# Attention of a decoder layer: where the compressed parts of query tiles 4 to 7 stand in the order of work

## The chip, the core and the metric

The kernel is one launch on one core of a Trainium2 chip. The metric is the device time in microseconds. TensorE (PE) does matrix products and turns (transposes), its weight loads are shown apart (PEld), VectorE (DVE) and ScalarE (ACT) do elementwise work and reductions, GpSimd (POOL) adds and SyncE (SP) issues the DMA. Engines run their own instruction lists in order and wait for each other by semaphores.

## What is computed

One layer of a hybrid decoder, for a prompt of 1024 tokens and for a decode step of 8 sequences. The change touches only the prompt's attention, in which each query has four parts: three branches of the sparse group, with 8 heads in 2 key groups, and a latent part with 4 heads.

```python
def prompt_layer(x, c, lw, cw, rel_bias, w_uv, w_out):
    ...
    o_cmp, o_sel = map_query_blocks(
        lambda q, p: nsa_cmp_sel(q, p, kc, vc, c_end, ks_b, vs_b, m_ov, rel_bias), (q_a,), pos)
    ...
    o_win = window_attend(q_a.reshape(B, nb, QBLK, G_A, R_A, HD_A), pos.reshape(nb, QBLK),
                          band(kv_a[:, :, 4]), band(kv_a[:, :, 5]), k_pos, rel_bias).reshape(B, T, G_A, R_A, HD_A)
    ...
    o_lat = map_query_blocks(lambda ql, qr, p: mla_attend(ql, qr, ckv, k_rope, p, pos), (q_lat, q_rope), pos)
    x = merge_out(x, gate, gates, o_cmp, o_sel, o_win, z_a, o_lat, z_b, w_uv, w_out)
```

`o_cmp` attends to 63 compressed keys, `o_sel` to the selected blocks (for the prompt, all keys up to the query), `o_win` to the last 512 keys, `o_lat` to all keys in the latent space. The three sparse branches are gated and added, so their order is free.

## The kernel before

Queries are cut into 8 tiles of 128. For each tile there are four kinds of work: `cmp` (compressed), `win` (local), `sel` (selected) and `mla` (latent). The list `STAGES` gives their order, and from it a planner makes `UNITS`, the steps that all engines run through in the same order. A `cmp` unit has four heads of 64 keys, and a tile has two; a `win` or `sel` unit has two heads, and a tile has four of either; an `mla` unit has two heads, and a tile has two. From tile 4 on a local part is preceded by one unit `old`: the scores of all 8 heads against the oldest of its five key tiles, to which VectorE adds a mask and which it keeps in SBUF (L1848, L1856).

In PSUM the scores have two slots, each a pair of banks, that units take in turn; `sel` and `mla` units of over four key tiles take both. `PREV` holds who had a slot before, and `QK_AT[u]` the units whose scores are issued as soon as unit u's exponentials (or, for `old`, VectorE's copy) free their slot. So TensorE's list for a unit u is: the scores in `QK_AT[u]`, then for each chunk of up to four probability tiles the turn (L1747) and the value products of the chunk two earlier (`AV_LAG`; L1712 for cmp, L1722 for turned local and selected groups, L1725 for the others). Scores are L1678 for cmp, L1687 and L1696 for mla, L1700 for old, win and sel.

VectorE's list for a unit u is: finishes that are due at u's first chunk, the minima (`extremes`: L1878, L1891, L1914, for cmp L1899 and L1903) of the units in `QK_AT[u]`, then copies of turned chunks out of PSUM (L1835) and the finishes due at later chunks. A finish (`dve_finish`; L1964, L1968, L1980 for the sparse branches, L1946 and L1951 for mla) divides a group's result by its sum and multiplies it with the gate. A group is half a tile's heads in one kind. ScalarE computes the exponentials (L1803 for turned groups, L1806 for others) and copies the other chunks (L1821).

Two waits matter for the change. Scores into a slot wait for the exponentials that read it before (`pe_scores`). And the results of a group lie in bank 6 or 7 of PSUM by turns, so the first value products of a group wait until the group two before it is finished:

```python
def values(c):
    wait_copied(pe, c)
    og = UNITS[CHUNKS[c][0]][-1]
    if og >= 2:
        pe.wait_ge(s_fin, og - 1)
    pe_values(pe, c)
```

When a finish is due on VectorE is set by chunk counts, not by when it could run:

```python
FIN_AT = {c: [og for og, g in enumerate(GROUPS) if CH_OF[g[3]][-1] + AV_LAG + (2 if TURNS_BACK[og] else 1) == c]
          for c in range(NCH + 4)}
```

After the attention come the output projection of the prompt and the decode step; both wait for the last finish.

Of the kernel before, what the change touches and what calls it, by code (L numbers as in the profile page):

```python
# [24 lines left out]
NT = SEQ // P  # L25
# [89 lines left out]
def build(nc, x_prompt, x_sample, cache_nsa, cache_mla, state_win, page_table, c_prompt, c_sample,  # L115
# [3 lines left out]
    with ExitStack() as ctx:  # L119
# [1393 lines left out]


        STAGES = [(i, kind) for i in range(4) for kind in ("sel", "win", "cmp", "mla")]
        STAGES += [(i, "cmp") for i in range(4, NT)] + [(i, kind) for i in range(4, NT) for kind in ("win", "sel", "mla")]
        UNITS, GROUPS = [], []
        for i, kind in STAGES:
            k0 = max(0, i - 4) if kind == "win" else 0
# [1544 lines left out]
```

## Time and profile before

| | us |
|---|---|
| median of 3 runs (lowest to highest) | 1113.71 (1111.62 to 1114.09) |
| time of the profiled execution | 1115.21 |
| its span, first to last instruction | 1113.2 |
| TensorE busy | 1075.2 (97%) |
| VectorE busy | 624.6 (56%) |
| ScalarE busy | 362.5 (33%) |

The attention stands between about 390 and 750 us of the span. A busy time counts matrix products to their modelled ends, so the idle times that a row gives in brackets, and the gaps between starts, say more on TensorE than its share. A bracket names who ended the idle time.

### The profile page before, as it was taken

Reading aid. Unit: us, or ns where it says so; the run is one execution under the profiler, and the core shown is the slowest. Engines: PE = TensorE matmul, PEld = TensorE weight load, DVE = VectorE, ACT = ScalarE, POOL = GpSimd, SP = SyncE. Lnnn points to the kernel's source line nnn. Section 1 sums busy time; section 2 is a strip of 40 time slices with the busy share of each in tenths; the row PEclk is TensorE's granted clock in tenths of the full one; section 3 lists DMA queues with packets and bytes.
Section 4 is the critical chain, followed back from the end, with each engine's and each line's share of the span. In section 5 each row is a group of like instructions: output and inputs, shape, how many; then the busy total and the mean of one; then the engine's idle time right before and its main releaser. Section 6 shows DMA issues by size and latency. Waiting matters only on the chain. (4 is left out here: it accounts for less than half of the span.)

```text
span 1113.2 us, 22587 instructions
## 1 busy us (share of the span) xinstructions
PE 1075.2 (97%) x8368; PEld 763.3 (69%) x8368; DVE 624.6 (56%) x1627; ACT 362.5 (33%) x893; POOL 86.5 (8%) x184
## 2 busy tenths in 40 slices
PE   6899999999999999998999999999999999999997
PEld 3455599998886677776776657664544576777775
DVE  0645323463423477769677766742323588888883
ACT  0322001121112475546555555631112133333330
POOL 0210100110000011101101010011000200000000
PEclk9899999999999999999999999999999999999998
DMA  9933270001006240000000000005794467878781
GB/s 355 310 115 94 72 211 2 16 19 72 1 1 122 44 116 2 1 1 2 1 2 1 2 1 2 1 1 119 169 307 152 142 217 262 271 274 275 261 251 51
DMA packets 96612, 120.25 MB, mean 108 GB/s; under 512 B 31569, under 2 KB 65380, under 8 KB 95480
## 3 DMA queue, kind: packets, MB, share of 16 engines
q1 hardware_dynamic: 96504, 118.81, 34.4%
q8 instruction: 68, 1.11, 0.4%
q14 instruction: 40, 0.33, 0.1%
HBM read 104.41 MB, written 14.36 MB: 107 GB/s over the span
## 5 line engine op out<-in xcount | busy, mean ns | idle before, releaser
L549 PE MATMUL PS<-AR 128*128 128x256 f32 (+2 forms) x896 | 219.7, 403 | 0.0
L549 PEld LDWEIGHTS PS<-AR 128*128 128x128 f32 x896 | 167.8, 190 | 45.2 <-issue 6.2
L2090 PE MATMUL PS<-AR 128*128 128x512 f32 x256 | 112.3, 592 | 0.0
L1747 PE MATMUL PS<-CA,AR 128*128 128x128 f32 x704 | 111.4, 282 | 0.8 <-ACT AR L1821 0.8
L963 DVE TENSOR_TENSOR AR<-PS,AR 128x256 f32<-128x256 f32 (+2 forms) x80 | 36.2, 452 | 134.4 <-PE PS L549 134.3
L1747 PEld LDWEIGHTS PS<-CA,AR 128*128 128x128 f32 x704 | 77.0, 143 | 44.6 <-issue 31.7
L1821 ACT ACTIVATE AR<-PS 128x512 f32<-128x512 f32 (+1 forms) x108 | 58.2, 546 | 125.1 <-PE PS L1747 124.5
L1725 PE MATMUL PS<-AR 128*128 128x65 f32 (+1 forms) x688 | 89.3, 271 | 0.0
L2090 PEld LDWEIGHTS PS<-AR 128*128 128x128 f32 x256 | 47.5, 190 | 54.0 <-issue 54.0
L1725 PEld LDWEIGHTS PS<-AR 128*128 128x128 f32 x688 | 84.3, 192 | 0.0
L1806 ACT ACTIVATE AR<-PS,SM_ 128x512 f32<-128x512 f32 (+4 forms) x192 | 76.6, 471 | 15.9 <-DVE SM_ L1914 8.8
L1700 PE MATMUL PS<-AR 64*128 64x512 f32 (+3 forms) x384 | 74.1, 491 | 6.6 <-ACT AR L1803 3.9
L1835 DVE COPY AR<-PS 128x512 f32<-128x512 f32 (+1 forms) x100 | 57.3, 586 | 15.5 <-PE PS L1747 15.1
L1803 ACT ACTIVATE AR<-PS,SM_ 128x512 f32<-128x512 f32 (+2 forms) x80 | 51.5, 655 | 15.4 <-DVE SM_ L1914 15.3
L760 ACT ACTIVATE AR<-PS 128x256 f32<-128x256 f32 (+2 forms) x20 | 8.0, 402 | 139.7 <-PE PS L549 98.6
L1876 DVE TENSOR_REDUCE SM_<-PS 128x1 f32<-128x512 f32 (+1 forms) x48 | 29.9, 664 | 41.8 <-PE PS L1696 30.2
L1722 PE MATMUL PS<-AR 128*64 128x128 f32 x656 | 50.0, 282 | 1.2 <-DVE AR L1980 1.2
L2183 DVE TENSOR_TENSOR AR<-PS,AR 128x512 f32<-128x512 f32 x16 | 11.1, 692 | 71.0 <-PE PS L2090 71.0
L541 PE MATMUL PS<-AR 128*64 128x128 f32 x896 | 49.8, 273 | 0.0
L541 PEld LDWEIGHTS PS<-AR 128*64 128x64 f32 x896 | 48.8, 137 | 1.3 <-issue 1.2
L1992 POOL TENSOR_TENSOR AR<-AR 128x256 f32<-128x256 f32 x32 | 23.3, 727 | 326.3 <-DVE AR L1980 325.7
L1700 PEld LDWEIGHTS PS<-AR 64*128 64x128 f32 x384 | 28.9, 185 | 26.3 <-ACT AR L1803 11.9
(364 smaller groups left out, 1622.9 us busy)
## 6 DMA issues: line engine op xcount, KB each, us to landing
AR<-in_cache_nsa SPq DMA_DIRECT2D x128, 256.0 KB, 5.0
AR<-in_cache_mla SPq DMA_DIRECT2D x128, 96.0 KB, 3.7
AR<-in_x_prompt SPq DMA_DIRECT2D x16, 512.0 KB, 4.6
AR<-in_w_ada SPq DMA_DIRECT2D x3, 2048.0 KB, 11.4
AR<-in_w_in SPq DMA_DIRECT2D x6, 1024.0 KB, 8.4
AR<-in_w_ada SPq DMA_DIRECT2D x8, 512.0 KB, 4.3
AR<-in_w_out SPq DMA_DIRECT2D x4, 1024.0 KB, 10.0
AR<-in_w_out SPq DMA_DIRECT2D x2, 2048.0 KB, 17.5
```

Source lines behind the costliest of these rows:

```text
L541: mm = pe.matmul(bank[64 * h:64 * h + 64, P * r:P * r + P], weights[:, k, h, 64 * r:64 * r + 64], tokens[:, k, :], start=(fresh and r == 0 ...
L549: mm = pe.matmul(bank[:, 0:WIDE[g]], tokens[:, k, :], w, start=(fresh and k == 0), stop=(last and k == 3), skip_group_check=True)
L963: return dve.tensor_tensor(out, src, other, ALU.add)
L1700: mm = pe.matmul(scores(u, gi, o, o + P * n), QT[64 * g:64 * g + 64, r, q], keys[64 * g:64 * g + 64, ks], start=True, stop=True)
L1722: mm = pe.matmul(ob[64 * g:64 * g + 64, P * (r % 2):P * (r % 2) + P], (VS1 if kind == "sel" else VW1)[:, kb, g, 0:64], tile, start=(n == 0 ...
L1725: mm = pe.matmul(out, tile, v, start=(n == 0), stop=(n == nb - 1))
L1747: mm = pe.transpose(PS[:, 4 + c % 2, P * (t - t0):P * (t - t0) + P], tile(u, t), ident)
L1803: act.activation(probs(u, gi, lo, hi), sc, ACT.Exp, bias=NM[:, at, gi:gi + 1], scale=-1.0, accum_out=TOT[og % 4][:, slot:slot + 1]).then_i ...
L1806: act.activation(probs(u, gi, lo, hi), sc, ACT.Exp, bias=NM[:, at, gi:gi + 1], scale=-1.0).then_inc(s_exp, 1)
L1821: evac(act, c, lambda o, i: act.activation(o, i, ACT.Copy), s_evA)
L1835: copy(PTB[:, c % 4, 0:nt, :], PS[:, 4 + c % 2, 0:P * nt].rearrange("p (t q) -> p t q", t=nt)).then_inc(done, 1)
L2090: mm = pe.matmul(PS[0:n, 2 + 2 * (m % 2) + c, :], YTO[m % 2][:, f, 0:n], weights[:, f, 512 * c:512 * c + 512], start=(f == 0), stop=(f == 7))
```

## The change

The order list of tiles 4 to 7. Before, the compressed parts of these four tiles stand in a row (eight units), followed by the local, selected and latent parts tile by tile. After, each tile's compressed part stands straight ahead of its own local part. Tiles 0 to 3 are unchanged.

```diff
         STAGES = [(i, kind) for i in range(4) for kind in ("sel", "win", "cmp", "mla")]
-        STAGES += [(i, "cmp") for i in range(4, NT)] + [(i, kind) for i in range(4, NT) for kind in ("win", "sel", "mla")]
+        STAGES += [(i, kind) for i in range(4, NT) for kind in ("cmp", "win", "sel", "mla")]
```

All that the planner derives from the list (slots, chunks, groups, due places of finishes) follows from it.

## Rows read from the trace of the kernel before

**Rows 1.** The page: busy time of each engine, share of the span, instructions.

```profile
PE 1075.2 (97%) x8368; PEld 763.3 (69%) x8368; DVE 624.6 (56%) x1627; ACT 362.5 (33%) x893; POOL 86.5 (8%) x184
```

**Rows 2.** Stretches: length; busy us (instructions) PE, PEld, DVE, ACT, POOL; clock; DMA.

```profile
510.00:516.30 6.30, 5.49 (x50) 4.69 (x48) 5.72 (x20) 4.86 (x20) 0.00 (x0) 1.00 0.00 0
516.30:526.00 9.70, 6.58 (x41) 3.81 (x42) 9.25 (x31) 6.29 (x23) 0.00 (x0) 1.00 0.01 2
565.70:576.30 10.60, 10.19 (x82) 7.75 (x84) 9.28 (x26) 5.29 (x17) 1.45 (x2) 1.00 0.00 0
```

**Rows 3.** Timeline of TensorE, 505 to 526: start, us, instruction, count [idle before <-releaser].

```profile
505.03 0.61 PE L1678 MATMUL PS<-SM_,AR 128*128 128x128 f32 x4
505.48 0.38 PE L1747 MATMUL PS<-CA,AR 128*128 128x128 f32 x2
...
512.80 0.71 PE L1678 MATMUL PS<-SM_,AR 128*128 128x128 f32 x4 [0.24 <-ACT AR L1806]
...
514.42 1.16 PE L1700 MATMUL PS<-AR 64*128 64x128 f32 x16 [0.24 <-ACT AR L1806]
...
515.79 0.61 PE L1712 MATMUL PS<-SM_,AR 128*128 128x130 f32 x4
516.33 1.13 PE L1700 MATMUL PS<-AR 64*128 64x512 f32 x4
...
521.29 1.13 PE L1700 MATMUL PS<-AR 64*128 64x512 f32 x4 [1.95 <-ACT AR L1803]
...
525.81 0.44 PE L1722 MATMUL PS<-AR 128*64 128x128 f32 x4 [1.17 <-DVE AR L1980]
```

**Rows 4.** Timeline of VectorE in the same stretch.

```profile
518.29 0.68 DVE L1878 TENSOR_REDUCE SM_<-PS 128x2 f32<-128x512 f32 x1
...
522.50 0.68 DVE L1878 TENSOR_REDUCE SM_<-PS 128x2 f32<-128x512 f32 x1
...
524.83 0.18 DVE L1964 RECIPROCAL SM_<-PS 128x4 f32<-128x4 f32 x1
...
525.58 0.68 DVE L1835 COPY AR<-PS 128x512 f32<-128x512 f32 x1
```

**Rows 5.** Timeline of TensorE where tile 5's local part begins.

```profile
565.70 2.02 PE L1700 MATMUL PS<-AR 64*128 64x128 f32 x20
567.65 0.66 PE L1747 MATMUL PS<-CA,AR 128*128 128x128 f32 x4
...
570.14 1.06 PE L1725 MATMUL PS<-AR 128*128 128x129 f32 x8
571.13 1.99 PE L1700 MATMUL PS<-AR 64*128 64x512 f32 x8
...
576.23 0.66 PE L1722 MATMUL PS<-AR 128*64 128x128 f32 x8
```

**Rows 6.** Timeline of TensorE where tile 6's local part begins.

```profile
620.51 2.02 PE L1700 MATMUL PS<-AR 64*128 64x128 f32 x20 [0.67 <-ACT AR L1806]
622.46 0.66 PE L1747 MATMUL PS<-CA,AR 128*128 128x128 f32 x4
...
626.60 1.99 PE L1700 MATMUL PS<-AR 64*128 64x512 f32 x8
...
631.71 0.66 PE L1722 MATMUL PS<-AR 128*64 128x128 f32 x8
```

**Rows 7.** Timeline of TensorE where tile 7's local part begins.

```profile
680.25 2.02 PE L1700 MATMUL PS<-AR 64*128 64x128 f32 x20
682.20 0.66 PE L1747 MATMUL PS<-CA,AR 128*128 128x128 f32 x4
...
687.01 1.99 PE L1700 MATMUL PS<-AR 64*128 64x512 f32 x8
...
692.11 0.66 PE L1722 MATMUL PS<-AR 128*64 128x128 f32 x8
```

**Rows 8.** Stretches: a stretch early in the span.

```profile
42.00:60.00 18.00, 18.00 (x86) 10.00 (x81) 11.69 (x16) 5.69 (x13) 4.14 (x6) 0.88 0.64 220
```

## The prediction

> **What bounds the kernel now.** I read the page first: TensorE is busy for 97% of the span and no other engine comes near [rows 1]. That alone makes each instruction of TensorE cost its time and each wait of TensorE cost its time too, wherever it stands. The change moves whole units of attention work and alters none, so the question is where TensorE waits. The table by stretches answers that [rows 2]: around the four compressed tiles (510 to 516.3 us) TensorE is busy for 5.49 of 6.30 us, in the stretch behind them, where tile 4's local part begins, for only 6.58 of 9.70, and where tile 5's local part begins straight behind a latent part it is busy for 10.19 of 10.60. So the two kinds of start differ. The timelines of TensorE and VectorE show why.
>
> In the run of compressed units one takes 1.62 us from its scores to the next ones' (512.80 to 514.42) [rows 3]: each has two score products (0.45 us, 505.03 to 505.48), two turns and two value products, and TensorE ends up waiting for ScalarE's exponentials.
>
> Behind the run comes what I call the handover: from the scores of the oldest key tile ("old", 514.42, 16 instructions) to the first value products of the local part (L1722, 525.81), 11.39 us [rows 3]. In it TensorE waits twice: 1.95 us ahead of 521.29, for the exponentials of the first local unit, and 1.17 us ahead of 525.81, for L1980 on VectorE. The second wait is the finish of the compressed half: `values` lets a group write its PSUM bank only when the group two before is finished, and the group two before the first local group is the first compressed half of the tile in front. VectorE issues that finish behind the minima of three local units. VectorE is busy for 9.25 of the 9.70 us [rows 2]: from the first local minima (518.29) over the third unit's (522.50) to that finish (524.83) it runs without a break, and 7.52 us pass from 518.29 to 525.81 [rows 4]. So in the handover behind compressed units VectorE sets the pace.
>
> At tiles 5, 6 and 7 the old scores stand behind the exponentials of the latent part's last unit. The group two before is then a latent half, finished long ago, and the turns and values of the latent unit lie on TensorE while VectorE does the minima. From the old scores to the first local values it takes 10.53, 11.20 and 11.86 us there [rows 5 to 7], nearly all of it work.
>
> **The change, part by part.** The diff turns one list round. Unit counts, instructions and their shapes stay; no DMA is moved and neither SP nor POOL is passed by another step (POOL's adds follow the finishes, and cmp has none for these tiles). What moves is tiles 5, 6 and 7's compressed units, two each.
>
> (1) Taken out ahead of tile 4: six compressed units. Up to the third compressed unit's scores at 505.03 [rows 3] both orders are the same. There the new order puts tile 4's old scores, since the first compressed half of tile 4 holds the PSUM pair that old takes and its exponentials are done. With a handover of H from old scores to first local values, tile 4's first local values come at 505.03 + H instead of 525.81: a change of H - 20.78.
>
> (2) Put in at tile 5. Old 5 now needs the PSUM pair of compressed 5.0, and the two compressed units take the pairs that the latent unit frees. On TensorE's list that means: at 565.70 two compressed score groups (2 x 0.45), then the last latent unit's turns and values, 567.65 to 571.13 = 3.48 [rows 5], and only then old. Old starts at 565.70 + 0.90 + 3.48 = 570.08, and the first local values at 570.08 + H instead of 576.23: H - 6.15. What VectorE has in front of old (the two compressed units' minima, two PSUM copies and a latent finish) costs nothing as long as it fits into the 4.4 us from 565.70 to 570.08; if it doesn't, old waits for the last of it, at most a copy of 0.68 us at each tile [rows 4].
>
> (3) Tile 6: 620.51 + 0.90 + (626.60 - 622.46 = 4.14) = 625.55, against 631.71: H - 6.16 [rows 6]. Tile 7: 680.25 + 0.90 + (687.01 - 682.20 = 4.81) = 685.96, against 692.11: H - 6.15 [rows 7].
>
> (4) Sum: 4H - 20.78 - 6.15 - 6.16 - 6.15 = 4H - 39.24. Everything hangs on H, and it counts four times. The change is neutral at H = 9.81.
>
> What is H in the new order? The trace shows one such handover whole, 11.39 us, and the new ones have the same list on VectorE: minima of local units 1 and 2, the finish of a latent half (before: of a compressed half), minima of unit 3 with the second half of the oldest tile, the finish of the first compressed half, and only then do the values go. As a check by parts: old scores and turns take 1.37 us (514.42 to 515.79); then come eight value instructions of a latent half, 0.99 (570.14 to 571.13), where before there were four of a compressed one (0.54, 515.79 to 516.33); then unit 1's scores, 1.13; then VectorE's 7.52: 11.0 [rows 3 to 5]. In tiles 4 and 6 the next values are eight as well, and unit 2's scores reach VectorE up to 0.6 late: 11.6. I take the measured 11.39, which lies between. For the other end, if neither wait of the handover came back, H would be 11.39 - 1.95 - 1.17 = 8.27 [rows 3].
>
> With 11.39 the sum is 45.56 - 39.24 = +6.3 us; with 11.0 to 11.6 it is +4.8 to +7.2. In words: the change saves the waits between the six compressed units and some waiting at tile 4, and pays three times the handover that stalls, where before only one tile had it. Behind the first local values the two orders run the same list with the same waits between engines, so I see nothing later that would take up the delay. The output stage and the decode start from the last finish and shift with it.
>
> [...] The stretch 516.3 to 526, with 3.1 us without TensorE work in 9.70, shows a granted clock of 1.00, the 2.4 GHz level [rows 2]. [...]
>
> The span of the profiled execution is 1113.2 us and its time 1115.21, so 2.0 lie around it; the median of the runs is 1113.71. I set +6.3 on the median: 1120.0.
>
> **The rivals.** (A) The stalls don't come back whole. If the finish of the compressed half is early enough at tiles 4 to 7, only the 1.95 stays: H = 10.22 and the sum is +1.6, 1115.3. If the first wait goes instead, H = 9.44 and -1.5, 1112.2. For it: at tiles 5 to 7 more latent work lies on TensorE ahead of the local scores. Against it: that work stands ahead of the old scores in TensorE's list, so it delays VectorE's start and doesn't fill the time behind it.
>
> (B) The faster side: VectorE no longer sets the pace of the handover, H falls to 8.27 in all four places, and the sum is 33.08 - 39.24 = -6.2: 1107.5. It decides at H = 9.81, so more than half of the 3.12 us of waiting must go. For it: compressed units spread between heavy ones is just where their ScalarE waits find cover. Against it: VectorE's unbroken 7.52 us, in the same instructions and order [rows 4].
>
> (C) The clock falls in the three new stretches. From 42 to 60 us the granted clock was 0.88 [rows 8], that is 0.24 of 18 us at the 1.2 GHz level, a loss of about 2.2 us. Three such losses on top of the forecast: 6.3 + 6.5 = 12.8, 1126.5. [...]
>
> (D) That the compressed units don't come where the list says: the order of units decides TensorE's turns and values, but scores go as soon as a PSUM pair is free. At tiles 5 to 7 the latent unit holds both pairs, so both compressed score groups go together; old can't overtake, as it waits for compressed 5.0's exponentials. I leave it no chance of its own.
>
> **How the numbers follow.** Forecast 0.72, A 0.15, B 0.09, C 0.04. A measurement of this kernel can tell about 0.2% (2.2 us) from no change. The forecast's own range, +4.8 to +7.2, is wholly slower; with C that is 0.76. A lies within 0.2% on both its ends: 0.15. B is faster: 0.09. The range should reach into A's upper half and leave its lower half, B and C out: from 1115.0 to 1123.0, the upper end being the +7.2 with 0.68 us more at each of three tiles, where the cover in (2) is gone. That holds about 0.79.
>
> **What would show it.** In the changed kernel the values of tile 4's first local unit should come near 516.4, 9.4 earlier, with both waits still there. At each of tiles 5, 6 and 7 TensorE should show a wait of one to two us for L1803 ahead of the third local unit's scores and one of about 1.2 us for L1980 ahead of the first local values, and the gap between latent exponentials and first local values should have grown by about 5.2 us each. TensorE's busy time should fall at tile 4 and its idle time rise at tiles 5 to 7. A handover under 9.8 us would prove the sign wrong; a granted clock under 1.00 there would be C.

## The result and the profile after

The changed kernel took 1121.15 us (median; 1117.11 to 1122.47) against 1111.52 (1110.54 to 1114.09) for the kernel before in the same series: 1.0074 times as long, 95% interval 1.0056 to 1.0093. A second series gave 1.0051 [1.0031, 1.0070]. The span of the profiled execution grew from 1113.2 to 1118.9 us. Over all executions whose span is on record the median span is 1112.6 before (51 of them) and 1119.2 after (14), the lowest 1108.5 and 1115.1: +6.6 both times.

The page of the changed kernel, busy time of each engine (before: [rows 1]):

```profile
PE 1074.7 (96%) x8368; PEld 760.2 (68%) x8368; DVE 626.4 (56%) x1627; ACT 361.9 (32%) x893; POOL 87.2 (8%) x184
```

TensorE does the same work in the same busy time. What grew is its idle time: 1113.2 - 1075.2 = 38.0 us before, 1118.9 - 1074.7 = 44.2 after, +6.2. The timeline of TensorE in the changed kernel shows where; its lines answer to [rows 3] for tile 4 and to [rows 5 to 7] for tiles 5 to 7 (start, us, instruction, count, idle before and its releaser):

```profile
494.95 1.93 PE L1687 MATMUL PS<-AR 128*128 128x512 f32 x4
...
504.53 1.16 PE L1700 MATMUL PS<-AR 64*128 64x128 f32 x16
...
511.07 1.13 PE L1700 MATMUL PS<-AR 64*128 64x512 f32 x4 [0.73 <-ACT AR L1803]
...
516.15 0.66 PE L1722 MATMUL PS<-AR 128*64 128x128 f32 x8 [1.72 <-DVE AR L1980]
...
556.05 1.16 PE L1678 MATMUL PS<-SM_,AR 128*128 128x128 f32 x8
557.04 0.60 PE L1747 MATMUL PS<-CA,AR 128*128 128x128 f32 x4
...
560.46 1.16 PE L1700 MATMUL PS<-AR 64*128 64x128 f32 x16
...
567.00 1.13 PE L1700 MATMUL PS<-AR 64*128 64x512 f32 x4 [1.18 <-ACT AR L1803]
...
571.64 0.66 PE L1722 MATMUL PS<-AR 128*64 128x128 f32 x8 [1.28 <-DVE AR L1980]
...
632.62 0.66 PE L1722 MATMUL PS<-AR 128*64 128x128 f32 x8 [1.72 <-DVE AR L1980]
...
698.04 0.66 PE L1722 MATMUL PS<-AR 128*64 128x128 f32 x8 [1.28 <-DVE AR L1980]
...
759.01 1.09 PE L2071 MATMUL PS<-CA,AR 128*128 128x128 f32 x8 [0.91 <-DVE AR L1951]
```

Two lines of the kernel before mark the same ends, the last work that both orders share ahead of the change and the first turn of the output stage:

```profile
495.54 1.94 PE L1687 MATMUL PS<-AR 128*128 128x512 f32 x4
...
753.08 1.09 PE L2071 MATMUL PS<-CA,AR 128*128 128x128 f32 x8 [0.91 <-DVE AR L1951]
```

From mark to mark it took 257.54 us before and 264.06 after, +6.52. Split at the first local values of each tile (L1722):

| stretch, us | before | after | change |
|---|---|---|---|
| mark to tile 4's values | 30.27 | 21.20 | -9.07 |
| tile 4's values to tile 5's | 50.42 | 55.49 | +5.07 |
| tile 5's to tile 6's | 55.48 | 60.98 | +5.50 |
| tile 6's to tile 7's | 60.40 | 65.42 | +5.02 |
| tile 7's to the output stage | 60.97 | 60.97 | 0.00 |

The handover, old scores to first local values, now takes 516.15 - 504.53 = 11.62 at tile 4 and 11.18, 11.62 and 11.18 at tiles 5 to 7, where before only tile 4 had one with a wait for L1980. At tile 5 both waits are in the lines above, 1.18 and 1.28 us; in the kernel before that start had neither [rows 5]. The stretches around the two starts, in the table that [rows 2] is from:

```profile
500.00:516.00 16.00, 13.70 (x107) 10.52 (x106) 14.24 (x44) 10.16 (x34) 3.60 (x5) 1.00 0.01 2
...
556.00:572.00 16.00, 13.49 (x107) 10.39 (x108) 13.22 (x38) 9.03 (x32) 1.46 (x2) 1.00 0.00 1
```

Tile 5's start has become much like tile 4's: TensorE idle for 2.30 and 2.51 of 16 us, VectorE busy for 14.24 and 13.22. VectorE's timeline at tile 5 shows the list that sets the pace from the first local minima on, as [rows 4] does for tile 4 before:

```profile
563.99 0.69 DVE L1878 TENSOR_REDUCE SM_<-PS 128x2 f32<-128x512 f32 x1 [0.38 <-PE PS L1700]
...
565.87 0.69 DVE L1878 TENSOR_REDUCE SM_<-PS 128x2 f32<-128x512 f32 x1
...
568.33 0.68 DVE L1878 TENSOR_REDUCE SM_<-PS 128x2 f32<-128x512 f32 x1
...
570.65 0.18 DVE L1964 RECIPROCAL SM_<-PS 128x4 f32<-128x4 f32 x1
...
571.07 0.42 DVE L1980 TENSOR_TENSOR AR<-PS,SM_ 128x256 f32<-128x256 f32 x1
```

From the first unit's minima (563.99) it works without a break to the finish at 571.07; TensorE's values follow at 571.64, 7.65 us after 563.99 (before, tile 4: 7.52 [rows 4]). The 3.53 us of the handover ahead of that, 560.46 to 563.99, are TensorE's list: VectorE waits there for the scores of the first unit (0.38 us).

### The profile page after: what moved, and what is told of

The parts are those of the page before. It is cut to its first block, busy times and chain, and to the rows that moved or that the text cites. A ratio compares the mean times of both kernels' runs of the same rounds, so it can differ in the third digit from the quotient of the medians.

```text
span 1118.9 us, 22587 instructions
## 1 busy us (share of the span) xinstructions
PE 1074.7 (96%) x8368; PEld 760.2 (68%) x8368; DVE 626.4 (56%) x1627; ACT 361.9 (32%) x893; POOL 87.2 (8%) x184
## 4 chain that ended last, share of the span: by engine, by line
PE 83%; issue 8%; DVE 4%; SPq 3%; ACT 1%; DMA 1%; POOL 0%; ACTq 0%; POOLq 0%; DVEq 0%
PE PS L549 19%; PE PS L2090 10%; PE PS L1747 7%; PE PS L1725 6%; PE PS L1700 6%; PE PS L541 4%; PE PS L1722 4%; PE PS L2592 3%; PE PS L1687 3%; PE PS L2554 2%; PE PS L2605 2%; PE PS L1696 2%; PE PS L1243 1%; PE PS L648 1%; SPq L377 1%
## 5 line engine op out<-in xcount | busy, mean ns | idle before, releaser
L1803 ACT ACTIVATE AR<-PS,SM_ 128x512 f32<-128x512 f32 (+2 forms) x80 | 51.5, 656 | 16.3 <-DVE SM_ L1914 16.2
L1722 PE MATMUL PS<-AR 128*64 128x128 f32 x656 | 50.0, 282 | 6.0 <-DVE AR L1980 6.0
```

The source lines that it names most:

```text
L1722: mm = pe.matmul(ob[64 * g:64 * g + 64, P * (r % 2):P * (r % 2) + P], (VS1 if kind == "sel" else VW1)[:, kb, g, 0:64], tile, start=(n == 0 ...
L1803: act.activation(probs(u, gi, lo, hi), sc, ACT.Exp, bias=NM[:, at, gi:gi + 1], scale=-1.0, accum_out=TOT[og % 4][:, slot:slot + 1]).then_i ...
```

## The experiments

**One tile alone.** Only tile 5's compressed part is moved; those of 4, 6 and 7 stay in a row.

```diff
-        STAGES += [(i, kind) for i in range(4, NT) for kind in ("cmp", "win", "sel", "mla")]
+        STAGES += [(i, "cmp") for i in (4, 6, 7)]
+        STAGES += [(i, kind) for i in range(4, NT) for kind in (("cmp",) if i == 5 else ()) + ("win", "sel", "mla")]
```

> Only tile 5's compressed part leads its own local part; those of tiles 4, 6 and 7 stay in a row ahead of tile 4. Theory (each tile that begins with its compressed part pays one handover of 11.2 to 11.6 us from old scores to first local values, VectorE setting its pace): two units of 1.62 us fewer in the row, -3.2; at tile 5 11.2 - 6.15 = +5.0; together +1.8 us over the kernel before, and tiles 6 and 7 as before (11.2 and 11.9 us from old scores to values, no wait for L1980). Rival (breaking the row up costs once, not by tiles): the whole +6 already here. Rival (the cost is spread over the tiles' later work): tile 5's handover under 10.5 and the loss behind it.

The ratio to the kernel before is 0.9994 [0.9969, 1.0018], too wide to decide about 1.8 us; the medians even point the other way (1111.93 against 1114.44), at a mean granted clock of 0.992 against 0.990. So the whole time does not show the cost, and what follows rests on one trace (line numbers here are one higher):

```profile
507.45 0.61 PE L1679 MATMUL PS<-SM_,AR 128*128 128x128 f32 x4
...
513.61 1.16 PE L1701 MATMUL PS<-AR 64*128 64x128 f32 x16 [0.34 <-ACT AR L1807]
...
569.82 1.16 PE L1701 MATMUL PS<-AR 64*128 64x128 f32 x16
...
576.36 1.13 PE L1701 MATMUL PS<-AR 64*128 64x512 f32 x4 [1.18 <-ACT AR L1804]
...
581.00 0.66 PE L1723 MATMUL PS<-AR 128*64 128x128 f32 x8 [1.28 <-DVE AR L1981]
```

The row of compressed parts, from its third unit's scores to old, shrank from 514.42 - 505.03 = 9.39 [rows 3] to 6.16: -3.23. Tile 5's handover is 11.18 with both waits, and tile 4's values to tile 5's take 55.49, the very +5.07 of the full change; tiles 6 and 7 keep 11.20 and 11.87. Mark to mark it is 259.88, +2.34; 0.51 of that is tile 4's handover, in a stretch with a granted clock of 0.72, so +1.83 without it. In the traces the bill is additive by tile.

**Less work for VectorE.** The local units' minima (L1878) are taken over 64 of the 256 columns of each of the unit's two heads and lowered by 60, so that each reduces 128 elements and not 512. On the changed kernel and, alone, on the kernel before:

```diff
-                        dve.tensor_reduce(nm, sc[:, :, 0:far], AX, ALU.min).then_inc(s_mx, 1)
+                        dve.tensor_reduce(nm, sc[:, :, 0:64 if kept else far], AX, ALU.min).then_inc(s_mx, 1)
...
-                        dve.tensor_tensor(nm, nm, EM[:, 2 * r:2 * r + 2], ALU.min).then_inc(s_mx, 1)
+                        dve.scalar_tensor_tensor(nm, nm, -60.0, EM[:, 2 * r:2 * r + 2], ALU.add, ALU.min).then_inc(s_mx, 1)
```

> The changed kernel with less work on VectorE in the handover: the far minima of a local unit are taken over 64 of the 256 columns per head, with a margin of 60 in the shift so that the softmax stays exact. One L1878 of a local unit falls from 0.69 to about 0.3 us. Theory (VectorE sets the pace of the handover): the second and third unit's savings count, as the second unit's minima wait for their scores; 0.8 us per tile, handovers of about 10.4 at tiles 5 and 7 instead of 11.18, 3.1 us less than the changed kernel in all, so about +3.3 over the kernel before. Rival (TensorE's own order, the latent turns ahead of the old scores, makes the whole stall): handovers stay at 11.2 to 11.6 and the time at +6.

> The kernel before with the same shorter minima, as a control. Theory: tile 4's handover, the only one behind compressed units, shrinks by up to 1.2 (11.39 to 10.2); at tiles 5 to 7 TensorE waits 0.0 to 0.6 us in all, so 0 to 0.4 each; together -1.2 to -2.4. Rival (VectorE paces every local part alike): -3 or more.

The changed kernel went to 1.0043 times the kernel before [1.0025, 1.0062]. VectorE and TensorE at tile 5, in that order:

```profile
562.39 0.29 DVE L1878 TENSOR_REDUCE SM_<-PS 128x2 f32<-128x128 f32 x1 [0.38 <-PE PS L1700]
...
564.27 0.29 DVE L1878 TENSOR_REDUCE SM_<-PS 128x2 f32<-128x128 f32 x1 [0.40 <-PE PS L1700]
...
566.34 0.28 DVE L1878 TENSOR_REDUCE SM_<-PS 128x2 f32<-128x128 f32 x1
```

```profile
558.86 1.16 PE L1700 MATMUL PS<-AR 64*128 64x128 f32 x16
...
569.25 0.66 PE L1722 MATMUL PS<-AR 128*64 128x128 f32 x8 [0.89 <-DVE AR L1980]
```

Each of the three minima lost 0.40 us, VectorE gave 0.40 back as a wait for the second unit's scores, and the handovers fell by 0.8 each, to 10.82, 10.39, 10.82 and 10.37. Mark to mark: 260.84, which is -3.22 against the changed kernel and just the four handovers. On the kernel before the ratio was 0.9982 [0.9962, 1.0002]; tile 4's handover fell to 10.56, those of tiles 5 to 7 to 10.13, 11.04 and 11.46, and the stretch lost 1.81. TensorE's list is untouched in both runs. So the stalled handover follows VectorE: 0.8 us at each of four places after; before, 0.83 at tile 4 and only 0.40, 0.16 and 0.40 at tiles 5 to 7.

**Old ahead of the compressed units.** In the changed kernel, the oldest key tile's scores go before the tile's compressed part:

```diff
-            if kind == "win" and i >= 4:
-                UNITS.append(("old", i, 0, [(r, g) for r in range(R) for g in range(G)], k0, 1, len(GROUPS)))
+            if kind == "cmp" and i >= 4:
+                UNITS.append(("old", i, 0, [(r, g) for r in range(R) for g in range(G)], i - 4, 1, len(GROUPS)))
```

> As the changed kernel, but at tiles 4 to 7 the old unit stands ahead of the two compressed units instead of behind them, so that its scores go before the latent turns and values and VectorE has its sum and minima done early. Theory (two terms: TensorE's list before the first local scores, then 7.5 to 7.7 us of VectorE): only the first term shrinks, by 1.2 us, of which the second unit's scores, which now wait for the compressed exponentials, take 0.4 back: first local values 0.8 us earlier at tiles 5 to 7 and 1.2 at tile 4, -3.7 us against the changed kernel, +2.6 over the kernel before. Rival (the place of the old scores is the whole cause): back to the kernel before, -6. Rival (only VectorE counts): no change.

It took 1.0049 times the kernel before [1.0032, 1.0066]; mark to mark 260.47, -3.59 against the changed kernel. TensorE at tile 5:

```profile
558.25 1.16 PE L1700 MATMUL PS<-AR 64*128 64x128 f32 x16
...
573.02 0.66 PE L1722 MATMUL PS<-AR 128*64 128x128 f32 x8 [1.72 <-DVE AR L1980]
```

The first wait is gone, since old's share of VectorE's work now lies further ahead. The wait for L1980 stays, 1.36 or 1.72 us in every tile. So in this trace old's place carries 3.6 of the 6.5 us and is not the whole cause. The sum came as expected (-3.7), the split did not: 0.67 us at tile 4 instead of 1.2, and 1.29 at tile 6 instead of 0.8. The whole time does not show the gain either: the median is 1120.34 against 1121.26 for the changed kernel in the same series, at a mean granted clock of 0.987 against 0.990.

**The finish ahead of the third minima.** In the changed kernel, the minima of the third local unit are put behind the finishes and copies of the first:

```diff
+                late = UNITS[u][0] == "win" and UNITS[u][1] >= 4 and UNITS[u][3][0] == (0, 0)
                 for v in QK_AT[u]:
-                    extremes(v)
+                    if not late:
+                        extremes(v)
...
+                for v in QK_AT[u] if late else []:
+                    extremes(v)
```

> As the changed kernel, but VectorE does the third local unit's minima behind the two compressed finishes and the copies of the first unit's chunks, so that the first local values no longer wait behind them. Theory (VectorE's work as a whole is the bound, the wait for L1980 only its place): the wait for L1980 falls from 1.3 to 1.7 us to 0.4 to 0.8, but the third unit's exponentials and, behind them on ScalarE, the copy of the second unit's first chunk come 2.5 us later, and TensorE waits about 2 us for that copy: +1.1 us a tile, +4.5 against the changed kernel. Rival (the finish in VectorE's list is what costs): 0.85 us a tile gained, -3.4.

It took 1.0111 times the kernel before [1.0089, 1.0134], longer than the change itself. TensorE, and then ScalarE, at tile 5:

```profile
576.12 0.66 PE L1722 MATMUL PS<-AR 128*64 128x128 f32 x8 [0.27 <-DVE AR L1984]
...
581.74 0.41 PE L1747 MATMUL PS<-CA,AR 128*128 128x128 f32 x2 [2.07 <-ACT AR L1821]
```

```profile
579.66 0.69 ACT L1803 ACTIVATE AR<-PS,SM_ 128x512 f32<-128x512 f32 x1 [3.60 <-DVE SM_ L1914]
...
581.00 0.59 ACT L1821 ACTIVATE AR<-PS 128x512 f32<-128x512 f32 x1
```

The wait for the finish (L1984 here) falls to 0.27 us and the handover to 10.17. But ScalarE now waits 3.60 us for the third unit's minima, and behind those exponentials stands its copy of the second unit's turned chunk, for which TensorE waits 2.07 us. The clean pair, tile 6's values to tile 7's, takes 66.51 us against 65.42: +1.09. So the due place of that finish is only the spot where VectorE's lateness shows; moved away, the lateness shows elsewhere, a little larger. Mark to mark it is 272.12, 8.1 us over the changed kernel, of which some 3.3 are this (+4.5 was expected); nearly all the rest is a lower clock, told at the end.

**The compressed part behind the local part** ("win", "cmp", "sel", "mla" for tiles 4 to 7, with the local part starting the gated sum):

```diff
-        STAGES += [(i, kind) for i in range(4, NT) for kind in ("cmp", "win", "sel", "mla")]
+        STAGES += [(i, kind) for i in range(4, NT) for kind in ("win", "cmp", "sel", "mla")]
...
-        FIRST = [kind == ("sel" if i < 4 else "cmp") for kind, i, half, last in GROUPS]
+        FIRST = [kind == ("sel" if i < 4 else "win") for kind, i, half, last in GROUPS]
```

> Compressed parts of tiles 4 to 7 behind their local part, ahead of the selected one (win, cmp, sel, mla). Theory widened (two small units directly ahead of any wide unit don't give TensorE enough work for the time that VectorE and ScalarE need for the wide one): no stalled handover at the local parts, 13.5 us less up to tile 4's first local values, but at each of four tiles 2.2 us of compressed work and about 2 us of waiting ahead of the selected part's first turns: +3.5 over the kernel before, with waits for L1803 at each sel part. Rival (it is only the old unit behind compressed ones): no wait there, 13.5 less 9 = -4.5.

It took 1.0127 times the kernel before [1.0098, 1.0156]. Mark to mark it is 269.13, +11.59, of which two stretches at a lower clock (0.86 and 0.72) take about 3.4, so some +8 where +3.5 was expected: the sign was right, the size was not. TensorE at tile 6's selected part:

```profile
652.00 2.04 PE L1700 MATMUL PS<-AR 64*128 64x512 f32 x8 [2.60 <-ACT AR L1803]
...
657.03 0.68 PE L1712 MATMUL PS<-SM_,AR 128*128 128x130 f32 x4 [1.30 <-DVE AR L1980]
```

The local starts are free of the wait for L1980, and tile 4's values come 13.7 us earlier than before, as expected (-13.5). But a selected part behind compressed units stalls as well: 2.05 to 2.66 us for exponentials at each tile, as expected, and 1.2 to 1.3 for the finish of the local half, which was not. These four unexpected waits, 4.94 us together, are about the size of the miss.

**Compressed parts away from the old units.** The compressed parts of tiles 4 to 7 stand one by one among the parts of tiles 1 to 3:

```diff
-        STAGES = [(i, kind) for i in range(4) for kind in ("sel", "win", "cmp", "mla")]
-        STAGES += [(i, kind) for i in range(4, NT) for kind in ("cmp", "win", "sel", "mla")]
+        STAGES = []
+        for i in range(4):
+            STAGES += [(i, "sel")] + {1: [(4, "cmp")], 2: [(5, "cmp")], 3: [(7, "cmp")]}.get(i, [])
+            STAGES += [(i, "win"), (i, "cmp"), (i, "mla")] + {2: [(6, "cmp")]}.get(i, [])
+        STAGES += [(i, kind) for i in range(4, NT) for kind in ("win", "sel", "mla")]
```

> The four compressed parts are taken out of the row and put singly among tiles 1 to 3: tile 4's behind sel 1, tile 5's behind sel 2, tile 6's behind mla 2, tile 7's behind sel 3. Tiles 4 to 7 then all begin their local part straight behind a latent part. Theory (what costs is a compressed part directly ahead of a local part with an old unit): no stalled handover is left. From 505.03 to 525.81 the kernel before has about 5 us of TensorE idle; of this some 0.5 stays at tile 4, and VectorE's load in tiles 1 to 3 may cost 0 to 1: -3.5 us against the kernel before (-2 to -5). Rival (compressed units cost their waits wherever they stand): within 1 us of before, with new waits for L1806 in tiles 1 to 3.

This version beats both kernels: 0.9971 times the kernel before [0.9956, 0.9986]. The attention as a whole, from its first wait to the output stage's first turn, took 361.73 us, against 365.56 before and 371.89 with the change. TensorE at tile 4's start (lines three higher) and the table by stretches:

```profile
508.93 1.16 PE L1703 MATMUL PS<-AR 64*128 64x128 f32 x16
...
517.27 1.13 PE L1703 MATMUL PS<-AR 64*128 64x512 f32 x4 [0.33 <-ACT AR L1806]
...
521.36 0.66 PE L1725 MATMUL PS<-AR 128*64 128x128 f32 x8
```

```profile
500.00:522.00 22.00, 21.67 (x149) 14.57 (x147) 15.67 (x47) 10.30 (x29) 3.59 (x5) 1.00 0.00 1
```

From old to the first values it is 12.43 us here, longer than any handover of the kernels before and after, and yet nearly free: the latent units' turns and values lie in it, so TensorE is busy for 21.67 of 22 us. What costs is not a long handover but an empty one. Three of the moved parts stand straight ahead of the local parts of tiles 1 to 3, which have no old unit, and TensorE shows no new wait of more than 0.2 us there.

**The changed kernel once more**, in the same series as the last experiments:

> The changed kernel once more, for more executions of it beside the kernel before. Theory: from the first attention scores' wait to the first turn of the output stage +6.3 us against the kernel before (371.9 against 365.6), handovers of 11.62, 11.18, 11.62 and 11.18 again, and a time some 6.5 us above the kernel before. Rival (the change also lets the granted clock fall more often, as the first six executions' +8.2 could mean): +8 or more between the medians, with a lower mean clock.

The ratio was 1.0051 [1.0031, 1.0070], and the handovers 11.62, 11.17, 11.62 and 11.17, the same to 0.01 us. From the first attention scores' wait to the output stage it took 378.60 us where 371.9 stood: this profiled execution shows a lower clock in places (last section). The medians are 6.3 us apart at mean clocks of 0.990 and 0.989, so the rival (+8 or more at a lower clock) did not come.

## Why the prediction was right, and where not

- **What bounds the kernel, and that H counts four times: shown.** Expected were 4 x 11.39 = 45.56 us of handovers; measured are 11.62 + 11.18 + 11.62 + 11.18 = 45.60. The stretch grew by 6.52 where +6.3 stood. In the traces, moving one tile alone gave its share exactly, and cutting VectorE's minima moved each handover and, four times over, the sum.
- **That 11.39 fits so closely is luck.** It was one place's value, 3.87 us from old scores to first local minima and 7.52 behind them. The new handovers are put together otherwise, 3.53 + 8.09 in tiles 4 and 6 and 3.53 + 7.65 in tiles 5 and 7, and their mean happens to be 11.40. The check by parts (11.6 and 11.0) had the two kinds and is the sounder working. And VectorE sets the pace only behind the first minima; the 3.53 us ahead of them are TensorE's list, as the experiment with old first shows.
- **Step (1), tile 4:** expected 11.39 - 20.78 = -9.4; measured -9.66 by the clock of the span (516.15 against 525.81), of which 0.59 is an earlier arrival of the whole stretch: -9.07.
- **Steps (2) and (3), tiles 5 to 7:** expected +5.24, +5.23 and +5.24; measured +5.07, +5.50 and +5.02. The cover in (2) held: old follows at 560.46 with no wait, 4.41 us behind the compressed scores at 556.05, against 4.38 worked out.
- **The size of the two waits missed.** Expected was the pair of tile 4 before, 1.95 for L1803 and 1.17 for L1980, together 3.12. Measured were 0.73 and 1.72 in tiles 4 and 6, and 1.18 and 1.28 in tiles 5 and 7, together 2.45 and 2.46. The trace of the changed kernel shows what splits them: between the scores of the first and second local unit stand eight latent value products at tile 4 and four at tile 5 (TensorE at tiles 4 and 5, then VectorE at tile 4):

```profile
508.22 1.06 PE L1725 MATMUL PS<-AR 128*128 128x129 f32 x8
...
564.15 0.61 PE L1725 MATMUL PS<-AR 128*128 128x129 f32 x4
```

```profile
510.39 0.69 DVE L1878 TENSOR_REDUCE SM_<-PS 128x2 f32<-128x512 f32 x1 [0.44 <-PE PS L1700]
```

The four more fill 0.45 us of TensorE's first wait, and bring the second unit's scores later by as much; VectorE waits 0.44 us for them, and the finish comes later by that. Tiles 6 and 7 show the same two cases.

- **Rival A** (one wait stays away) and **B** (both do): neither came. The experiment with old first shows what A would have looked like: the first wait gone at each tile, and 3.6 us with it.
- **Rival C** (the clock falls in the three new stretches) did not come in either profiled execution of the changed kernel: the rows behind the waits of tiles 5, 6 and 7 show a clock of 1.00 in both. Only tile 4's, which stalls in the kernel before too, fell in the second one (0.72, last section). The argument against C was too short all the same, since one profile of a stretch doesn't tell that the clock always stays up in it. The Trainium skill's "TensorE: Matmul & The Clock Gate", section "HAM oscillation — how this bites in real kernels", tells of a kernel that falls back to the slow clock in every round because it waits longer for its data than it works in between. In the new stretches TensorE waits 0.73 to 1.72 us at a time and works for longer in between, so no run here shows that case. On the difference between the two kernels the clock has little effect: median and lowest span both differ by the same 6.6 us.
- **The forecast of 1120.0** was 6.3 above the median known then. The first series gave +9.6, the second +0.51% (5.7 us); the steps explain 6.5 us, which lies in the intervals of both (+6.2 to +10.3 us and +3.5 to +7.8), and no run shows a mechanism for more. The changed kernel's median is nearly the same in both series (1121.15 and 1121.26); it is the kernel before that moved, 1111.52 against 1114.92. So how near 1120.0 came to 1121.15 depends in part on which executions were taken.
- **That nothing later takes up the delay: shown.** From tile 7's first values to the output stage both kernels take 60.97 us.

## What to carry to other kernels

A small unit directly ahead of a wide one (here local parts with an old unit, and the selected parts of tiles 4 to 7) is poor cover: it gives TensorE little to do while VectorE works through the wide unit's minima, so if such a start stalls once, moving small units in front of every wide one repeats the stall. Price one stalled start, multiply by the number of starts, and set that against what the row of small units wastes. In this kernel the small units cost least where the work on both sides filled the time. And a wait that ends on a finish can be only the place where the engine's whole list comes due.

## What was not expected of the hardware

The granted clock fell to the 1.2 GHz level in some executions of a program and not in others, behind waits of TensorE. The table by stretches of the changed kernel's second profiled execution, and below it the first of these stretches in its first one:

```profile
388.00:394.00 6.00, 5.89 (x30) 4.98 (x30) 2.93 (x19) 2.96 (x12) 0.00 (x0) 0.52 1.02 217
394.00:400.00 6.00, 6.00 (x30) 5.66 (x29) 2.62 (x11) 2.81 (x11) 0.00 (x0) 0.50 0.90 324
520.00:526.00 6.00, 5.53 (x36) 3.25 (x38) 4.43 (x13) 2.07 (x8) 0.00 (x0) 0.72 0.00 0
572.00:578.00 6.00, 3.81 (x30) 2.75 (x30) 5.76 (x21) 5.81 (x22) 0.00 (x0) 1.00 0.00 0
```

```profile
388.00:394.00 6.00, 5.80 (x49) 4.76 (x50) 4.29 (x28) 5.05 (x18) 0.00 (x0) 1.00 1.04 209
```

From 388 us on, just behind a wait of 1.22 us at the start of the attention, the second execution's TensorE got 30 instructions done in 6 us instead of 49; up to tile 4's first values that cost 134.21 - 129.03 = 5.2 us, in work that the change doesn't touch. The same wait stands in all ten profiles of this study, and in five of them the clock fell behind it. Behind tile 4's handover (520 to 526) the clock was 0.72, worth 1.6 us, where the first execution had 1.00; behind tile 5's (572 to 578) it stayed at 1.00. With the third minima late, where TensorE waits 2.07 us a second time in each tile, three of the four tiles show it, about 1.6 us each; with the compressed part behind the local one, two stretches do. From the output stage's first turn to the end of the span the ten profiles take 355.4 to 360.1 us, again in work that no run touches. So the whole times of two single executions can differ by some us for reasons that lie outside the change, and what decides in which execution the clock falls stays open.
